# Router products of row tile 1 moved behind the last output-projection tile, and those of tiles 3 and 4 put together behind the last transposes

## The chip, the core and the metric

The kernel runs on one core of one Trainium2 chip. The time is the device time of one execution in microseconds, given as the median of three runs. The core's engines work side by side and hand work to each other through semaphores: TensorE (PE, with weight loads shown as PEld), VectorE (DVE), ScalarE (ACT), GpSimd (POOL) and SyncE (SP). The last two here mostly issue transfers (DMA).

## What is computed

Two layers of a trunk for 640 rows of 1024 numbers: 128 context rows and 512 latent rows, that is five row tiles of 128. Each layer has two kinds of attention, an output projection, and then a mixture of 16 experts. The part that matters here stands between the output projection and the experts:

```python
mixed = (jax.nn.sigmoid(g_a) * y_a + jax.nn.sigmoid(g_b) * y_b) @ lp['w_out']
x = x + gt1 * mixed
h2 = rms_norm(x, lp['g_norm2']) * (1 + sc2) + sh2
x = x + gt2 * moe(h2, lp['w_router'], lp['b_router'], lp['w_gate'], lp['w_up'], lp['w_down'])
```

`moe` first takes `h @ w_router` (1024 by 16), from which each row gets its group, its two experts and their weights. Which rows go to which expert is known only after this, so the gathers of rows and weights for the experts wait for it.

## The kernel before

Every engine has its own program, written out by hand in the order in which it runs. Nothing is scheduled at build time, so the order of the statements is the order on the engine. All of it runs once for each of the two layers (l = 0, 1).

**The stretch that the change touches.** The output projection has two column halves. The second half, ("w_out", 1), runs tile by tile (`project_by_tile`, L1924): row tile t takes four weight units of six products each, 24 products of 128x512 in all, and after each tile `w_out_behind(t)` (L2150) puts small work between two tiles. For each row tile there is a chain over three engines:

- DVE, `residual(1, t)` (L1599, L1601): the sum of tile t times its gate, added to x. It waits for tile t's last product.
- ACT squares the row (L933) and takes the root (L938), DVE finishes the inverse root (L1318 to L1326) and makes the normed and modulated row `hrow` (L1286, L1288). The end of L1288 is the signal `h_ready`.
- PE, `h2_transposes(t)` (L2145): waits for `h_ready`, then eight 128x128 transposes (recorded at L1873) in two groups of four, into two buffers of PSUM that take turns.
- ACT, `mid_evac(t)` (L940): copies both groups into `h2T[t % 2]` (L924). There are two such buffers, so for t >= 2 it waits for the router of tile t - 2.
- PE, `router(t)` (L2136): eight products of the transposed rows with `wr`, 128x16 each (L2141, two records each, "x16"), in plain f32. It waits for `mid_evac(t)`.

After the router of tile 4, ACT takes one tanh over the scores of all five tiles (L1148). DVE then works out the groups and ranks until `member` is written (L1638). PE adds up positions with it (L2173, L2175), DVE computes slots up to `inv_i` (L1700), and with that POOL can issue the first gather of rows (`xg`, L792), and the expert stage begins.

**Work that fills gaps on PE.** `keep_busy(n, bank)` (L1787) is n products of 128x256 whose result nobody reads. `fill_pair(p, n)` (L1858) is `head_pair(p)`, which computes part p of the next layer's modulation (eight recorded products of 32x512 at L1854), and in layer 1, where there is no next layer, `keep_busy(n, 1)` in its place.

**SP's queue.** Parts 3 to 7 of the modulation weights (two transfers of 512 KB each, L589) are loaded in order, in three buffer pairs in turn. Part p >= 3 waits until PE has used part p - 3. Ahead of part 6 stands the transfer of x to memory (`x_spill`, L652, 2560 KB). Behind part 7 SP waits for the end of that transfer and for `etab` from DVE, and only then issues the experts' weights (L647). In layer 1 the modulation loads are left out, and `x_spill` waits only for the last `residual`.

Of the kernel before, what the change touches and what calls it, by code (L numbers as in the profile page):

```python
# [27 lines left out]
NT = 5  # L28
# [109 lines left out]
def program(nc, w_stream, w_gu, w_dn, x_in, c_cols, params, b_mod2, vecs, g_norm2, da_kc, da_vc, na_kc, na_vc, na_bias,  # L138
# [3 lines left out]
    with ctx:  # L142
# [1643 lines left out]
        def _(pe):  # L1786
            def keep_busy(n, bank):  # L1787
                for _ in range(n):
                    pe.matmul(ps[:, bank, 0:4 * HD], ident[:], rope_c[:].rearrange("p a b -> p (a b)"), start=True, stop=True)  # L1789
# [36 lines left out]
            for l in range(DEPTH):  # L1826
# [17 lines left out]
                def head_pair(p):  # L1844
                    if l + 1 == DEPTH:
                        return
                    b = p % 3
                    if p == 0:
                        pe.wait_ge(sg_ready.sem, sg_ready.at(l, N_GATES - 1))
                    pe.wait_ge(h_loaded[b].sem, h_loaded[b].at(l, p // 3))  # L1850
                    for i in range(2):
                        for j in range(2):
                            row = 64 * i + 32 * j
                            ins = pe.matmul(ps[row:row + 32, 7, :], c_act[:, p, :], raw_h[p][i][:, j, :],  # L1854
                                            start=(p == 0), stop=(p == KC - 1))
                    ins.then_inc(h_used[b].sem, 1)

                def fill_pair(p, n):  # L1858
                    head_pair(p)
                    if l + 1 == DEPTH:  # L1860
                        keep_busy(n, 1)

                def transposes(key, srcs):

                    n = TR_NO[key]
                    if n >= 2:
                        before, split = TR[n - 2]
                        if split:
                            pe.wait_ge(tr_dve.sem, tr_dve.at(l, TR_SPLIT_NO[before]))
                        else:  # L1870
                            pe.wait_ge(tr_act.sem, tr_act.at(l, n - 2))
                    for j, src in enumerate(srcs):
                        ins = pe.transpose(ps[:, 5 + n % 2, j * P:(j + 1) * P], src, ident[:])  # L1873
                    ins.then_inc(tr_done.sem, 1)

                def blocks(ap, n=4):
                    return [ap[:, j * P:(j + 1) * P] for j in range(n)]
# [7 lines left out]
                def bank_free(kind, t):  # L1885

                    b = PJ.index(kind)
                    if b > 0:
                        pb = PJ[b - 1]
                        if pb in PJ_ACT:  # L1890
                            pe.wait_ge(pj_act.sem, pj_act.at(l, PJ_ACT.index(pb) * NT + t))
                        else:
                            pe.wait_ge(pj_dve.sem, pj_dve.at(l, PJ_DVE.index(pb) * NT + t))

                def unit_tile(out, u, k, nq, t, src_hi, src_lo):

                    s = uslot[u]
                    cs = slice(t * P, (t + 1) * P)
                    for j in range(2):
                        kc = 2 * k + j  # L1900
                        ins = pass3(out, src_hi[:, kc, cs], src_lo[:, kc, cs], hi[s][:, j, :], lo[s][:, j, :],
                                    kc == 0, kc == 2 * nq - 1)
                    return ins

                def project(kind, src_hi, src_lo, before_tile=None, after_unit=None):

                    nq = KQ[kind[0]]
                    for k in range(nq):
                        u = FIRST[kind] + k
                        s = uslot[u]  # L1910
                        pe.wait_ge(is_lo.sem, is_lo.at(l, SPLIT_NO["u", u]))
                        for t in range(NT):
                            if k == 0:
                                bank_free(kind, t)
                            if before_tile is not None:
                                before_tile(k, t)
                            ins = unit_tile(ps[:, t, :], u, k, nq, t, src_hi, src_lo)
                            if k == nq - 1 and t < NT - 1:
                                ins.then_inc(pj_done.sem, 1)
                        ins.then_inc(used[s].sem, 1)  # L1920
                        if after_unit is not None:
                            after_unit(k)

                def project_by_tile(kind, src_hi, src_lo, after_tile, before_unit=None):  # L1924

                    nq = KQ[kind[0]]
                    for t in range(NT):
                        bank_free(kind, t)
                        for k in range(nq):
                            u = FIRST[kind] + k  # L1930
                            s = uslot[u]
                            if before_unit is not None:
                                before_unit(k, t)
                            if t == 0:
                                pe.wait_ge(is_lo.sem, is_lo.at(l, SPLIT_NO["u", u]))
                            ins = unit_tile(ps[:, t, :], u, k, nq, t, src_hi, src_lo)
                            if t == NT - 1:
                                ins.then_inc(used[s].sem, 1)
                            elif k == nq - 1:
                                ins.then_inc(pj_done.sem, 1)  # L1940
                        after_tile(t)
# [194 lines left out]
                def router(t):  # L2136
                    if t == 0:
                        pe.wait_ge(pj_dve.sem, pj_dve.at(l, PJ_DVE.index(("w_out", 1)) * NT))
                    pe.wait_ge(tr_act.sem, tr_act.at(l, TR_NO[("h2", t, 1)]))
                    for k in range(KC):  # L2140
                        ins = pe.matmul(ps[:, 0, t * N_EXP:(t + 1) * N_EXP], h2T[t % 2][:, k, :], wr[:, k, :],  # L2141
                                        start=(k == 0), stop=(k == KC - 1))
                    ins.then_inc(rt_done.sem, 1)

                def h2_transposes(t):  # L2145
                    pe.wait_ge(h_ready.sem, h_ready.at(l, t))
                    for j in range(2):
                        transposes(("h2", t, j), blocks(hrow[:, t, 512 * j:512 * j + 512]))

                def w_out_behind(t):  # L2150
                    if t >= 2:
                        router(t - 2)
                    if t >= 1:
                        h2_transposes(t - 1)

                project(("w_out", 0), hT_hi, hT_lo, before_tile=m_split,
                        after_unit=lambda k: head_pair(k // 2) if k % 2 else None)
                project_by_tile(("w_out", 1), hT_hi, hT_lo, w_out_behind)
                fill_pair(2, 2)
                keep_busy(1, 1)  # L2160
                router(NT - 2)
                keep_busy(1, 1)
                h2_transposes(NT - 1)
                keep_busy(1, 1)
                router(NT - 1)
                fill_pair(3, 2)
                keep_busy(5, 1)

                pe.wait_ge(member_ready.sem, member_ready.at(l, 0))
                for t in range(NT + 1):  # L2170
# [229 lines left out]
```

## Time and profile before

| | |
|---|---|
| median of three runs | 1669.17 us (1662.9 to 1676.27) |
| profiled execution | 1663.05 us, its span 1661.3 us |
| granted TensorE clock, mean | 0.978 |
| TensorE busy | 1546.9 us, 93% of the span, 8180 products |
| VectorE busy | 899.8 us, 54% |
| ScalarE busy | 700.4 us, 42% |
| GpSimd busy | 297.8 us, 18% |
| chain that ended last, by engine | PE 81%, DMA 7%, DVE 6%, issue 2%, ACT 2% |

Each digit in the next lines is the busy share (or the granted clock) of one fortieth of the span, 41.5 us, in tenths. The stretch of the change is the 14th and 15th digit (layer 0, around 590 us) and the 34th (layer 1, around 1400 us).

```profile
PE   4999999999999989999779999999999999899992
DVE  1566664446555662455576656553465556345554
PEclk9999999999999999999989999999999999999996
DMA  8541205534375379999835512354345253799847
```

The profiled execution is 6 us below the median of the three runs; the difference lies inside the spread of those runs.

### The profile page before, as it was taken

Reading aid. Unit: us, or ns where it says so; the run is one execution under the profiler, and the core shown is the slowest. Engines: PE = TensorE matmul, PEld = TensorE weight load, DVE = VectorE, ACT = ScalarE, POOL = GpSimd, SP = SyncE. Lnnn points to the kernel's source line nnn. Section 1 sums busy time; section 2 is a strip of 40 time slices with the busy share of each in tenths; the row PEclk is TensorE's granted clock in tenths of the full one; section 3 lists DMA queues with packets and bytes.
Section 4 is the critical chain, followed back from the end, with each engine's and each line's share of the span. In section 5 each row is a group of like instructions: output and inputs, shape, how many; then the busy total and the mean of one; then the engine's idle time right before and its main releaser. Section 6 shows DMA issues by size and latency. Waiting matters only on the chain.

```text
span 1661.3 us, 21787 instructions
## 1 busy us (share of the span) xinstructions
PE 1546.9 (93%) x8180; PEld 1107.5 (67%) x8180; DVE 899.8 (54%) x1723; ACT 700.4 (42%) x1335; POOL 297.8 (18%) x321
## 2 busy tenths in 40 slices
PE   4999999999999989999779999999999999899992
PEld 2677777777787855555457777777777878555561
DVE  1566664446555662455576656553465556345554
ACT  4543554435422313445554455534454132144550
POOL 1001000011101014565200010000111010346540
PEclk9999999999999999999989999999999999999996
DMA  8541205534375379999835512354345253799847
GB/s 341 208 151 58 77 26 188 187 108 155 107 247 201 154 268 402 395 401 349 302 144 203 197 39 77 111 188 133 115 153 196 95 203 127 283 418 364 330 142 286
DMA packets 92376, 337.55 MB, mean 203 GB/s; under 512 B 20960, under 2 KB 21024, under 8 KB 89328
## 3 DMA queue, kind: packets, MB, share of 16 engines
q1 hardware_dynamic: 53136, 197.68, 32.7%
q0 software_dynamic: 38992, 135.86, 22.0%
q10 hardware_dynamic: 144, 2.62, 0.4%
q8 instruction: 65, 1.06, 0.3%
q14 instruction: 39, 0.32, 0.1%
HBM read 351.22 MB, written 47.35 MB: 240 GB/s over the span
## 4 chain that ended last, share of the span: by engine, by line
PE 81%; DMA 7%; DVE 6%; issue 2%; ACT 2%; SPq 1%; POOL 1%; POOLq 0%; ACTq 0%; DVEq 0%
PE ps L1881 17%; PE ps L1883 17%; PE ps L1882 17%; PE ps L1873 5%; PE ps L2211 5%; DMA xg<-h_d,inv_i 3%; PE ps L2260 3%; PE ps L2033 3%; PE ps L2015 2%; PE ps L1840 2%; PE ps L2093 2%; PE ps L2194 2%; PE ps L2227 2%; PE ps L1789 1%; PE ps L2067 1%
## 5 line engine op out<-in xcount | busy, mean ns | idle before, releaser
L1881 PE MATMUL ps<-hi,hT_hi 128*128 128x512 f32 x960 | 393.7, 410 | 6.0 <-ACT o_a L1091 3.0
L1883 PE MATMUL ps<-hi,hT_lo 128*128 128x512 f32 x960 | 377.4, 393 | 0.0
L1882 PE MATMUL ps<-lo,hT_hi 128*128 128x512 f32 x960 | 377.0, 393 | 0.0
L1881 PEld LDWEIGHTS ps<-hi,hT_hi 128*128 128x128 f32 x960 | 182.3, 190 | 64.4 <-issue 20.8
L1883 PEld LDWEIGHTS ps<-hi,hT_lo 128*128 128x128 f32 x960 | 181.7, 189 | 40.1
L1882 PEld LDWEIGHTS ps<-lo,hT_hi 128*128 128x128 f32 x960 | 182.7, 190 | 32.5
L887 ACT ACTIVATE hi<-raw 128x1024 fp32r<-128x1024 f32 x106 | 108.4, 1054 | 136.6 <-DMA raw<-w_stream 136.6
L1233 DVE TENSOR_TENSOR lo<-raw,hi 128x1024 fp32r<-128x1024 f32 x106 | 127.4, 1221 | 64.0 <-ACT hi L887 63.8
L1712 DVE TENSOR_TENSOR lo<-raw,hi 128x1024 fp32r<-128x1024 f32 x96 | 112.8, 1222 | 39.1 <-ACT hi L1158 39.1
L2211 PE MATMUL ps<-gu_a,xT 128*64 128x512 f32 x256 | 114.9, 602 | 6.2 <-DMA gu_b<-w_gu,eidx 6.2
L2211 PE MATMUL ps<-gu_b,xT 128*64 128x512 f32 x256 | 115.0, 603 | 0.0
L1158 ACT ACTIVATE hi<-raw 128x1024 fp32r<-128x1024 f32 x96 | 95.5, 1055 | 5.0 <-PE ps L1883 5.0
L1068 ACT ACTIVATE e_da<-ps,neg_m 128x640 f32<-128x640 f32 (+1 forms) x80 | 55.9, 704 | 71.4 <-DVE neg_m L1490 71.3
L1490 DVE TENSOR_REDUCE neg_m<-ps 128x1 f32<-128x640 f32 (+1 forms) x80 | 53.7, 713 | 56.5 <-PE ps L2022 38.3
L1755 DVE TENSOR_TENSOR hid<-ps,silu_g 128x256 f32<-128x256 f32 x36 | 15.3, 425 | 126.4 <-ACT silu_g L1184 125.5
L2211 PEld LDWEIGHTS ps<-gu_a,xT 128*64 128x64 f32 x256 | 34.1, 138 | 73.0 <-issue 73.0
L1184 ACT ACTIVATE silu_g<-ps 128x256 f32<-128x256 f32 x36 | 13.8, 383 | 132.6 <-PE ps L1883 60.9
L1348 DVE TENSOR_REDUCE ssum<-sq 128x8 f32<-128x512 f32 x40 | 27.3, 685 | 78.0 <-ACT stg L985 78.0
L984 ACT ACTIVATE sq<-ps 128x512 f32<-128x512 f32 x40 | 23.9, 598 | 105.0 <-PE ps L1883 105.0
L924 ACT ACTIVATE pT_na<-ps 128x384 f32<-128x384 f32 (+1 forms) x80 | 31.8, 447 | 78.4 <-PE ps L1873 78.4
L827 POOL DMA_INDIRECT ye_d<-ysb,row_i x36 | 50.7, 1409 | 63.2 <-DVE ysb L1729 54.6
L1789 PE MATMUL ps<-rope_c,ident 128*128 128x256 f32 x184 | 51.0, 429 | 10.4 <-DMA y<-ye_d 10.4
(312 smaller groups left out, 2884.4 us busy)
## 6 DMA issues: line engine op xcount, KB each, us to landing
raw<-w_stream SPq DMA_DIRECT2D x112, 512.0 KB, 4.1
raw<-w_gu SPq DMA_DIRECT2D x80, 512.0 KB, 9.5
raw_m<-w_stream SPq DMA_DIRECT2D x68, 512.0 KB, 5.4
raw<-w_dn SPq DMA_DIRECT2D x40, 512.0 KB, 8.2
bias_na<-na_bias POOLq DMA_DIRECT2D x32, 384.0 KB, 3.3
sg<-sg_d POOLq DMA_DIRECT2D x8, 1280.0 KB, 8.9
y<-ye_d SPq DMA_DIRECT2D x20, 512.0 KB, 7.6
raw_p<-w_stream SPq DMA_DIRECT2D x16, 512.0 KB, 16.1
```

What stands on the lines that cost most here:

```text
L887: act.activation(hi[s][:], raw[s][:], ACT.Copy).then_inc(is_hi.sem, 1)
L1068: act.activation(e_da[:, i % 2, m, 0:nk], ps_flat[:, m * 1024:m * 1024 + nk], ACT.Exp, bias=neg_m[:, 2 * (i % 2) + m:2 * (i % 2) + m + 1], ...
L1158: act.activation(hi[k][:], raw[w][:], ACT.Copy).then_inc(is_hi.sem, 1)
L1233: dve.tensor_tensor(lo[s][:], raw[s][:], hi[s][:].bitcast(F32), ALU.subtract).then_inc(is_lo.sem, 1)
L1490: dve.tensor_reduce(neg_m[:, c:c + 1], ps_flat[:, m * 1024:m * 1024 + nk], AX.X, ALU.max, negate=True).then_inc(mx_done.sem, 1)
L1712: dve.tensor_tensor(lo[w][:], raw[w][:], hi[k][:].bitcast(F32), ALU.subtract).then_inc(is_lo.sem, 1)
L1789: pe.matmul(ps[:, bank, 0:4 * HD], ident[:], rope_c[:].rearrange("p a b -> p (a b)"), start=True, stop=True)
L1873: ins = pe.transpose(ps[:, 5 + n % 2, j * P:(j + 1) * P], src, ident[:])
L1881: pe.matmul(out, w_hi, m_hi, start=first, stop=False)
L1882: pe.matmul(out, w_hi, m_lo, start=False, stop=False)
L1883: return pe.matmul(out, w_lo, m_hi, start=False, stop=last)
L2211: ins = pe.matmul(ps[cs, 0, :], xT[:, kc, cs], pair_gu[q % 2][h][:, kc * 512:(kc + 1) * 512], start=(kc == 0), stop=(kc == KC - 1))
```

## The change

`w_out_behind` runs the router of tile 0 behind tile 2, as before, but the router of tile 1 moves from behind tile 3 to behind tile 4, the last. The router of tile 2 stays behind tile 4, but goes from ahead of tile 3's transposes to behind them. After the projection, the transposes of tile 4 come at once, then the routers of tiles 3 and 4, and only then the products of modulation parts 2 and 3. The three single `keep_busy` products between these steps are gone, and the last `keep_busy` has four products in place of five. The same holds in both layers. No other engine's program is changed.

```diff
 def w_out_behind(t):
-    if t >= 2:
-        router(t - 2)
+    if t == NT - 1:
+        router(NT - 4)
+    elif t == 2:
+        router(0)
     if t >= 1:
         h2_transposes(t - 1)
+    if t == NT - 1:
+        router(NT - 3)
...
 project_by_tile(("w_out", 1), hT_hi, hT_lo, w_out_behind)
+h2_transposes(NT - 1)
+router(NT - 2)
+router(NT - 1)
 fill_pair(2, 2)
-keep_busy(1, 1)
-router(NT - 2)
-keep_busy(1, 1)
-h2_transposes(NT - 1)
-keep_busy(1, 1)
-router(NT - 1)
 fill_pair(3, 2)
-keep_busy(5, 1)
+keep_busy(4, 1)
```

On PE in layer 0, what stands around the end of row tile 4 (products of L1881 to L1883; L2141 are routers, h2T_165 and h2T_166 the two buffers of transposed rows, L1873 transposes, L1854 products of a modulation part, L1789 `keep_busy`). Before:

```order
L1883 MATMUL ps<-hi_54,hT_lo 128x512
L2141 MATMUL ps<-wr,h2T_165 128x16 x8
L1873 MATMUL ps<-ident,hrow 128x128 x8
L1854 MATMUL ps<-raw_h_211,c_act 32x512 x2
L1854 MATMUL ps<-raw_h_212,c_act 32x512 x2
L1789 MATMUL ps<-rope_c,ident 128x256
L2141 MATMUL ps<-wr,h2T_166 128x16 x8
L1789 MATMUL ps<-rope_c,ident 128x256
L1873 MATMUL ps<-ident,hrow 128x128 x8
L1789 MATMUL ps<-rope_c,ident 128x256
L2141 MATMUL ps<-wr,h2T_165 128x16 x8
```

and now:

```order
L1883 MATMUL ps<-hi_54,hT_lo 128x512
L2141 MATMUL ps<-wr,h2T_166 128x16 x8
L1873 MATMUL ps<-ident,hrow 128x128 x8
L2141 MATMUL ps<-wr,h2T_165 128x16 x8
L1873 MATMUL ps<-ident,hrow 128x128 x8
L2141 MATMUL ps<-wr,h2T_166 128x16 x8
L2141 MATMUL ps<-wr,h2T_165 128x16 x8
L1854 MATMUL ps<-raw_h_211,c_act 32x512 x2
L1854 MATMUL ps<-raw_h_212,c_act 32x512 x2
```

Behind the last product of tile 4 there are now four routers (tiles 1, 2, 3, 4) and two sets of transposes (tiles 3, 4) in a row, with no modulation or `keep_busy` product among them; part 2 of the modulation has moved behind all of them.

Behind that, up to the first product of the positions (L2175 before, L2176 now), before:

```order
L1854 MATMUL ps<-raw_m_67,c_act 32x512 x2
L1854 MATMUL ps<-raw_m_68,c_act 32x512 x2
L1789 MATMUL ps<-rope_c,ident 128x256 x5
L2175 MATMUL ps<-member,tri 128x16
```

and now, from part 2 on:

```order
L1854 MATMUL ps<-raw_h_212,c_act 32x512 x2
L1854 MATMUL ps<-raw_m_67,c_act 32x512 x2
L1854 MATMUL ps<-raw_m_68,c_act 32x512 x2
L1789 MATMUL ps<-rope_c,ident 128x256 x4
L2176 MATMUL ps<-member,tri 128x16
```

Between the last router and the positions stand two modulation parts and four `keep_busy` products in layer 0, where one part and five such products stood.

## Rows read from the trace of the kernel before

**Rows 1.** Chain of waits, layer 0: start us, us, what.

```profile
578.25 1.69 PE ps L2141 x16
...
586.34 1.69 PE ps L2141 x16
...
588.95 1.00 PE ps L1854 x8
...
590.57 1.69 PE ps L2141 x16
...
592.79 0.45 PE ps L1873 x4
...
594.46 1.97 PE ps L2141 x16
596.46 0.25 ACT score L1148
```

**Rows 2.** Timeline of DVE, both layers: start us, us, line, shapes [idle before].

```profile
583.09 1.22 DVE L1288 TENSOR_TENSOR hrow<-hrow,sh 128x1024 f32<-128x1024 f32 x1
...
586.37 0.69 DVE L1599 TENSOR_TENSOR tmp<-ps,gt 128x512 f32<-128x512 f32 x1 [2.06 <-PE ps L1883]
...
591.16 1.22 DVE L1288 TENSOR_TENSOR hrow<-hrow,sh 128x1024 f32<-128x1024 f32 x1
...
600.16 0.24 DVE L1638 SCALAR_TENSOR_TENSOR member<-rank,goh 128x80 bf16<-128x80 f32 x1
...
1410.21 0.24 DVE L1638 SCALAR_TENSOR_TENSOR member<-rank,goh 128x80 bf16<-128x80 f32 x1
```

**Rows 3.** Timeline of PE behind the last router, both layers.

```profile
597.35 2.43 PE L1789 MATMUL ps<-rope_c,ident 128*128 128x256 f32 x10
600.45 0.18 PE L2175 MATMUL ps<-member,tri 128*128 128x16 bf16 x1 [0.68 <-DVE member L1638]
...
612.13 1.94 PE L1854 MATMUL ps<-raw_h,c_act 128*32 128x512 f32 x8
...
1406.32 4.96 PE L1789 MATMUL ps<-rope_c,ident 128*128 128x256 f32 x14
1411.11 0.17 PE L2175 MATMUL ps<-member,tri 128*128 128x16 bf16 x1
```

**Rows 4.** Timeline of PE's weight loads: eight at full clock, eight at half.

```profile
587.77 0.94 PEld L1873 LDWEIGHTS ps<-ident,hrow 128*128 128x128 f32 x8
...
858.01 1.57 PEld L1799 LDWEIGHTS ps<-ident,y 128*128 128x128 f32 x8 [3.09 <-ACT y L959]
```

**Rows 5.** Windows: us, busy by engine (PE first), then granted clock, DMA share, GB/s.

```profile
1403.50:1407.00 3.50, 3.13 (x23) 2.68 (x22) 0.22 (x1) 1.44 (x4) 0.15 (x1) 1.00 0.64 267
...
1407.50:1410.50 3.00, 3.00 (x9) 2.34 (x8) 2.69 (x11) 0.75 (x2) 0.00 (x0) 0.50 0.00 0
...
685.00:690.00 5.00, 2.99 (x15) 1.15 (x15) 3.77 (x5) 4.53 (x6) 3.16 (x3) 1.00 1.02 414
...
858.00:861.00 3.00, 2.98 (x11) 2.77 (x12) 2.97 (x5) 1.80 (x5) 0.00 (x0) 0.50 0.00 0
```

**Rows 6.** Windows of layer 0 for the transfers, the same columns.

```profile
590.00:594.00 4.00, 4.00 (x30) 3.54 (x30) 2.35 (x2) 2.12 (x4) 0.53 (x1) 1.00 0.64 195
...
594.00:601.00 7.00, 5.95 (x55) 4.39 (x54) 3.63 (x13) 2.13 (x4) 0.00 (x0) 1.00 0.98 399
...
606.00:610.00 4.00, 0.19 (x1) 0.00 (x0) 3.49 (x17) 0.00 (x0) 0.00 (x0) 0.81 0.79 266
...
618.00:621.00 3.00, 2.15 (x14) 1.62 (x13) 0.69 (x1) 0.94 (x2) 0.00 (x0) 1.00 0.29 112
```

**Rows 7.** SP's queue in layer 0: transfer of x, and SP's wait for DVE.

```profile
590.85 0.43 SPq L652 DMA_DIRECT2D x_spill<-x  x1
...
SPq L655 <- DVE etab L1671: 3.4, 1, 3.4
```

**Rows 8.** Source view of L652: landing of the two transfers of x.

```profile
DMA to landing us min/median/max: 7.8/10.3/12.8
```

## Prediction

> **What bounds the kernel now.** I first read the page: TensorE is busy for 93% of the span, and the chain that ended last lies on PE for 81%. The change touches one short stretch in each layer, so I went to the chain of waits there [rows 1]. From row tile 4's last product (586.34 in layer 0, where its next entry, a router, begins) to the tanh of the scores (596.46) it runs over router 2, modulation part 2, router 3, tile 4's transposes and router 4: 10.12 us. Then the timeline of DVE [rows 2]. Tile 4's `residual` starts at 586.37, released by PE, and `hrow` of tile 4 is ready at 591.16 + 1.22 = 592.38, that is 6.04 us after the tile's last product. Nothing on PE can shorten those 6.04 us, and PE fills them with useful and idle-hiding work of about the same length. So two things bound this stretch: when tile 4's products end, and how long PE needs from `hrow` to the end of router 4 (596.46 - 592.38 = 4.08 us).
>
> From the scores on, DVE is the bound: `member` is written at 600.16 + 0.24 = 600.40, 3.94 us after the tanh starts. PE has small products in this time. In layer 0 they end in time (the product of the positions waits 0.68 us for DVE); in layer 1 `member` is ready at 1410.45, but the first product of the positions starts at 1411.11, so PE is 0.66 us late there [rows 2, 3]. The windows show why [rows 5]: in layer 1 the granted clock went from 1.00 (2.4 GHz) to 0.50 (1.2 GHz) right behind router 4, and 14 `keep_busy` records took 4.96 us. Ahead of the fall PE had run transposes, one `keep_busy` product and 16 records of the router, and had hardly been idle: 3.13 us of 3.5 are busy.
>
> **The change part by part.**
>
> *Tile 4 ends earlier.* Router 1 leaves the gap between tiles 3 and 4: 1.69 us, as the row at 578.25 has it [rows 1]. Tile 4's last product then ends at 584.65. DVE is free for tile 4 when `hrow` of tile 3 is done, 583.09 + 1.22 = 584.31 [rows 2], so it is ready 0.34 us ahead, and `hrow` of tile 4 moves the full 1.69 us, to 590.69. ACT's copies for tiles 2 to 4 wait for routers 0 to 2, and these still come ahead of them. This part is a gain of 1.69 us per layer.
>
> *What follows tile 4 on PE.* Router 1, transposes 3, router 2: 1.69 + 0.94 + 1.69 = 4.32 us, done at 588.97. Then PE is idle until 590.69, 1.7 us, where `keep_busy` and part 2 stood. Then transposes 4, router 3, router 4. At full clock that is 0.94 + 1.69 + 1.97 (the last router, with its drain, 594.46 in [rows 1]) = 4.6 us: scores at 595.3, a gain of 1.2 us. The order now puts router 3 behind the transposes, which hides ACT's copy (about one transposes' length), but it lengthens PE's own path from `hrow`.
>
> *The clock.* Between the dense products of tile 4 and part 2 there are now about 10.6 us in which PE runs four routers, two sets of transposes and idles 1.7 us. Before, the same place had part 2 and three `keep_busy` products in it, and even so the clock fell in one of the two layers [rows 5]. A router is 16 weight loads with hardly a column to stream, and the row of 3.13 busy us shows that being busy in this way did not hold the clock. I therefore take it that the clock falls to 0.50 in both layers, ahead of transposes 4 or about there. The price comes from weight loads, which set the pace of both kinds: eight take 0.94 us at full clock and 1.57 us at half [rows 4], 0.196 us each; the clock of the second is that of the window 858 to 861 [rows 5]. Transposes 4 then cost 1.57 us, each router 16 x 0.196 = 3.14 us, and with 0.3 us of drain the path from `hrow` is 8.15 us: scores at 598.8, 2.4 us later than before. The bounds of this term are -1.2 and +2.4 us per layer. I take +2.0, near the half-clock end, since the clock may fall late or come back once within the 10.6 us.
>
> The page "TensorE: Matmul & The Clock Gate" of the Trainium skill (Part 1) has the low clock as the default state and activity of the array as what lifts it, which agrees with the fall behind routers that are counted as busy. Its section "HAM oscillation — how this bites in real kernels" warns of idle gaps; by that rule alone a gap as short as 1.7 us would leave the clock up, and the sum would be the first rival's.
>
> *Up to the positions.* PE now has two parts (1.00 us each) and 4 x 2 records of `keep_busy` at 2.43 / 10 = 0.243 us in layer 0, 3.9 us at full clock, against 3.94 us until `member`. So it just fits at full clock and has no reserve. At half clock it takes twice as long; a part in fact took 1.94 us at 612.13 [rows 3]. In layer 1 the clock came back about 3.4 us after it fell, with PE streaming all the time [rows 5]. With 3.4 us at half clock, 1.7 us of work are left undone: 5.6 us, 1.6 us late in layer 0. In layer 1 it is 8 x 2 = 16 records, also 3.9 us, so 1.6 us late, but 0.66 us of lateness is there already: +0.9 us. Bounds: 0 and +3.4 us in layer 0 (all of it at half clock), -0.66 and +3 us in layer 1.
>
> *SP's queue in layer 0.* Part 2's products end at 589.95 now and would end at 598.8 + 1.94 = 600.8, 10.8 us later, since they are moved behind the transposes and routers. Part 5's loads wait for them, and `x_spill`, issued at 590.85 [rows 7], stands behind part 5, parts 6, 7 and the experts' weights behind that. The transfers so far done in 590 to 601 are 0.64 x 4 + 0.98 x 7 = 9.4 us of full load [rows 6], less one 512 KB store of h2 (1.3 us at 399 GB/s): 8.1 us of transfers move behind 600.8. There is room for 0.21 x 4 + 0.71 x 3 = 3.0 us in the slack of 606 to 610 and 618 to 621 [rows 6], and the need for the weights itself moves by 3.6 us. That leaves 1.5 us of backlog when the expert stage starts, where the transfer engines are full (1.02 at 685, with PE only 2.99 of 5 us busy) [rows 5]. Bounds 0 and 1.5 us; I take 1.0. In layer 1 there are no such loads, and `x_spill` waits for DVE alone: nothing.
>
> *Removed products.* The `keep_busy` products had lain under the 6.04 us of DVE and ACT; without them the time is idle. Their price is the clock, above.
>
> **Sum.** Layer 0: 2.0 + 1.6 + 1.0 = 4.6 us. Layer 1: 2.0 + 0.9 = 2.9 us. Together +7.5 us, 1663.05 + 7.5 = 1670.5 us against the profiled execution. That execution was 6.1 us under the median of three, and the runs to come have a median of their own, so I carry the difference over: 1669.17 + 7.5 = 1676.7, say 1676 us, +0.4%.
>
> **Rivals.**
>
> *The clock stays up.* For it: the clock held over a wait of PE in the window at 685 (2.99 of 5 us busy, clock 1.00), between dense products [rows 5], and it held in layer 0 at 594 to 601 [rows 6]. Against it: the 10.6 us without dense products have no like in the trace. Layer 0: -1.2 us, and part 2 is 6.3 us later, which leaves some 0.4 us of transfers: -0.8 us. Layer 1: -1.2 - 0.66 = -1.9 us. Together -2.7 us: 1666.5 us.
>
> *The transfer of x holds up the experts' weights* (the other side, slower than my forecast and clearly slower than before). SP waits for the end of `x_spill` ahead of the weights. Before, it then still waited 3.4 us for `etab` [rows 7]. Now the transfer is issued 10.8 us later and `etab` comes 3.6 us later, so this reserve is used up and SP is late by 10.8 - 3.6 - 3.4 = 3.8 us if landing takes the 12.8 us of the slower of the two [rows 8]. It decides from a landing over 9.0 us on, and only if the first experts' products then wait for weights. With both other terms at their half-clock value: layer 0 2.4 + 1.6 + 3.8 = 7.8, layer 1 3.3, together +11.1: 1680 us. The shorter landing of 7.8 us speaks against it.
>
> *Layer 0 hides it.* The wait of PE near 685 is for a transfer. If that transfer does not depend on when the stage starts, layer 0's 4.6 us vanish and +2.9 us is left: 1672 us. Against it: transfers there are full from the start of the stage, and their start moves too.
>
> **How the numbers follow.** Main forecast 0.55, clock up 0.2, transfer of x 0.15, layer 0 hidden 0.1. The range must take in all four (1666.5 to 1680), and the spread of runs, from which a median of three can be off by some 4 us: 1663 to 1687. About 1% (16.7 us) is what a measurement of this kernel can tell from no change. None of the cases leaves it; beyond it lie only a sum of upper bounds, or a shift of the runs: slower 0.05, faster 0.03, within 1% 0.92.
>
> **What would show it.** Tile 4's transposes at 1.7 us earlier than now; a clock of 0.50 over routers 3 and 4, and weight loads of 0.196 us in them; scores 2 us later after tile 4's start; a first product of the positions that no longer waits for DVE in layer 0; `x_spill` issued about 11 us later. The forecast is wrong if the clock is 1.00 over router 4 in both layers, if `residual` of tile 4 does not move, or if PE waits for weights in the first expert tile of layer 0.

## The result, and the profile after

The changed kernel takes 1673.07 us (median of 20 runs, 1665.23 to 1679.67), the kernel before 1665.59 us on the same chips (20 runs, 1662.02 to 1676.27). The ratio is 1.0047, 95% interval [1.0034, 1.0060], or +7.8 us (the two medians differ by 7.5): a small loss, within the 1% that the forecast gave 0.92. The sum had said +7.5 us. Its terms did not come out so well, as the rows show.

The profiled execution after took 1671.73 us, its span is 1670.0 us (8.7 more than before) and its mean granted clock 0.970 (0.978 before). The page of the changed kernel, the same lines as before:

```profile
PE   4999999999999979999779999999999999899992
...
DVE  2576664446554752555575656553465555345554
...
PEclk9999999999999979999989999999999998999997
DMA  9541205534366269999835512354345253799847
```

In the clock's row the 15th digit has gone from 9 to 7 and the 34th from 9 to 8: these are the two stretches of the change. TensorE's own busy share hardly moved (only its 15th digit, from 8 to 7). Nor is this execution an exception: the mean granted clock of the 20 runs of the changed kernel lies between 0.968 and 0.973, that of 35 runs of the kernel before between 0.973 and 0.981. The windows of after there (engines in the order PE, PEld, DVE, ACT, POOL, then granted clock, DMA share, GB/s) answer to [rows 5, 6]:

```profile
584.50:590.00 5.50, 4.02 (x37) 3.92 (x36) 4.24 (x9) 3.38 (x7) 0.93 (x2) 1.00 0.26 100
590.00:604.00 14.00, 13.69 (x60) 10.41 (x61) 3.88 (x14) 2.92 (x5) 0.53 (x1) 0.51 0.25 86
1401.00:1406.50 5.50, 4.00 (x37) 3.90 (x36) 4.23 (x9) 3.38 (x7) 0.42 (x1) 0.97 0.93 393
1406.50:1419.00 12.50, 12.20 (x49) 11.49 (x50) 3.22 (x11) 2.92 (x5) 0.53 (x1) 0.50 0.30 122
```

The first row of each pair holds routers 1 and 2 and the transposes of tile 3, with 1.5 us idle, and the clock is still 1.00, or 0.97. It fell to 0.50 (1.2 GHz) at 590.38 in layer 0 and at 1406.17 in layer 1, around the end of PE's wait for `hrow` of tile 4, and stayed there for 13.7 us, through the transposes, routers 3 and 4 and what follows. The timeline of PE says what that costs; it answers to [rows 1, 3]. Layer 0 first, then layer 1:

```profile
584.05 1.85 PE L2141 MATMUL ps<-wr,h2T 128*128 128x16 f32 x16
585.75 1.07 PE L1873 MATMUL ps<-ident,hrow 128*128 128x128 f32 x8
586.66 1.86 PE L2141 MATMUL ps<-wr,h2T 128*128 128x16 f32 x16
590.31 1.93 PE L1873 MATMUL ps<-ident,hrow 128*128 128x128 f32 x8 [1.79 <-DVE hrow L1288]
592.04 6.85 PE L2141 MATMUL ps<-wr,h2T 128*128 128x16 f32 x32
598.82 1.94 PE L1854 MATMUL ps<-raw_h,c_act 128*32 128x512 f32 x8
600.52 1.93 PE L1854 MATMUL ps<-raw_m,c_act 128*32 128x512 f32 x8
602.39 2.79 PE L1789 MATMUL ps<-rope_c,ident 128*128 128x256 f32 x8
605.02 0.17 PE L2176 MATMUL ps<-member,tri 128*128 128x16 bf16 x1
```

```profile
1406.80 1.97 PE L1873 MATMUL ps<-ident,hrow 128*128 128x128 f32 x8 [1.80 <-DVE hrow L1288]
1408.56 6.85 PE L2141 MATMUL ps<-wr,h2T 128*128 128x16 f32 x32
1415.24 5.96 PE L1789 MATMUL ps<-rope_c,ident 128*128 128x256 f32 x16
1421.04 0.17 PE L2176 MATMUL ps<-member,tri 128*128 128x16 bf16 x1
```

The gap that the forecast placed ahead of the transposes of tile 4 is there: 1.79 and 1.80 us, forecast 1.7. Eight transposes then take 592.04 - 590.31 = 1.73 us from start to start, and two routers 598.82 - 592.04 = 6.78 us, 0.212 us a product. The timeline of DVE, which answers to [rows 2]:

```profile
584.25 0.69 DVE L1599 TENSOR_TENSOR tmp<-ps,gt 128x512 f32<-128x512 f32 x1 [0.32 <-PE ps L1883]
...
589.03 1.22 DVE L1288 TENSOR_TENSOR hrow<-hrow,sh 128x1024 f32<-128x1024 f32 x1
599.19 0.24 DVE L1629 SCALAR_TENSOR_TENSOR sel<-score,b_router_sb 128x80 f32<-128x80 f32 x1 [8.94 <-ACT score L1148]
...
602.62 0.24 DVE L1638 SCALAR_TENSOR_TENSOR member<-rank,goh 128x80 bf16<-128x80 f32 x1
...
605.77 0.41 DVE L1648 TENSOR_TENSOR nb<-ps,rc 128x240 f32<-128x240 f32 x1 [2.61 <-PE ps L2174]
```

`residual` of tile 4 (L1599) comes 2.12 us earlier than in [rows 2]; DVE ran 0.38 us ahead before the stretch already, so 1.74 us are the change's. DVE then stands idle for 8.94 us until the scores. `member` is ready at 602.86 and the positions' first product starts at 605.02, 2.16 us late. In layer 1 it is 1.66 us late, 0.66 before.

Both traces laid side by side, as the start of the same DVE instruction after less before, and with the offset at the head of each stretch (-0.38 and +5.94 us) taken off:

| | layer 0 | forecast | layer 1 | forecast |
|---|---|---|---|---|
| tile 4's `residual` | -1.74 | -1.69 | -1.76 | -1.69 |
| scores (`sel`, L1629) | +2.85 | +2.0 | +2.99 | +2.0 |
| positions (L1648) | +4.93 | +3.6 | +3.99 | +2.9 |
| first expert's `hid` (L1755) | +6.07 | +4.6 | +3.65 | +2.9 |

The stretches lose 6.07 + 3.65 = 9.7 us, the span 8.7. The offset falls between them, to 3.93 us at 763: before, the clock fell once at 755 among the experts, and after it did not. It grows again by the head of layer 1 and ends at +8.7.

Last, SP's queue in layer 0, from its timeline, its waits and the source view of L652, which answer to [rows 7, 8]:

```profile
601.66 0.43 SPq L652 DMA_DIRECT2D x_spill<-x  x1
...
SPq L655 <- DVE etab L1671: 2.6, 1, 2.6
SPq L642 <- DMA x_spill<-x: 1.8, 1, 1.8
...
DMA to landing us min/median/max: 9.6/10.4/11.1
```

`x_spill` is issued 10.8 us later, as forecast. SP now waits 1.8 us for its landing behind 2.6 us for `etab`, where it had waited for `etab` alone.

### The profile page after: what moved, and what is told of

It is laid out like the page before. It is cut to its first block, busy times and chain, and to the rows that moved or that the text cites. A ratio compares the mean times of both kernels' runs of the same rounds, so it can differ in the third digit from the quotient of the medians.

```text
span 1670.0 us, 21755 instructions
## 1 busy us (share of the span) xinstructions
PE 1554.7 (93%) x8164; PEld 1114.8 (67%) x8164; DVE 899.5 (54%) x1723; ACT 700.6 (42%) x1335; POOL 297.8 (18%) x321
## 4 chain that ended last, share of the span: by engine, by line
PE 81%; DMA 7%; DVE 6%; issue 2%; ACT 2%; SPq 1%; POOL 1%; POOLq 0%; DVEq 0%; ACTq 0%
PE ps L1881 17%; PE ps L1883 17%; PE ps L1882 16%; PE ps L1873 5%; PE ps L2212 5%; DMA xg<-h_d,inv_i 3%; PE ps L2261 3%; PE ps L2033 3%; PE ps L2015 2%; PE ps L1840 2%; PE ps L2093 2%; PE ps L2195 2%; PE ps L2228 2%; PE ps L1789 1%; PE ps L2067 1%
## 5 line engine op out<-in xcount | busy, mean ns | idle before, releaser
L1881 PE MATMUL ps<-hi,hT_hi 128*128 128x512 f32 x960 | 394.2, 411 | 6.0 <-ACT o_a L1091 3.0
L1883 PE MATMUL ps<-hi,hT_lo 128*128 128x512 f32 x960 | 378.3, 394 | 0.0
L1881 PEld LDWEIGHTS ps<-hi,hT_hi 128*128 128x128 f32 x960 | 182.9, 190 | 64.6 <-issue 19.1
L1883 PEld LDWEIGHTS ps<-hi,hT_lo 128*128 128x128 f32 x960 | 182.3, 190 | 40.4
L1755 DVE TENSOR_TENSOR hid<-ps,silu_g 128x256 f32<-128x256 f32 x36 | 15.3, 424 | 124.1 <-ACT silu_g L1184 107.3
L792 POOL DMA_INDIRECT xg<-h_d,inv_i x36 | 36.0, 1000 | 134.2 <-PE ps L2195 76.9
```

Of the source, the lines that this page charges most:

```text
L1881: pe.matmul(out, w_hi, m_hi, start=first, stop=False)
L1883: return pe.matmul(out, w_lo, m_hi, start=False, stop=last)
```

## The experiments

Theory: the loss is the clock. With no product of a modulation part and no `keep_busy` (the dense products, from here on) in the stretch, TensorE's clock falls and the path from `hrow` to the scores doubles. Rivals: the new order alone makes the path longer; the moved transfers cost the time; the late positions do. In this table "scores" is the time from the start of tile 0's `residual` (L1599, at 557.53 before the change) to `sel` (L1629) in layers 0 and 1, a stretch that spans everything moved; where an expectation speaks of the residual of tile 1, it is this one, the first of the five. "Late" is how long after `member` the positions' first product starts. Both are from one profiled execution of each kernel, the ratio from 6 to 20 runs. The last column is the granted clock of whole executions, as the mean over those runs (for the kernel before, over 35).

| kernel | scores | late | ratio to before | clock of the runs |
|---|---|---|---|---|
| before | 39.19, 39.08 | 0.06, 0.66 | 1 | 0.9766 |
| changed | 42.03, 42.10 | 2.16, 1.66 | 1.0047 [1.0034, 1.0060] | 0.9700 |
| e1_keep_in_gap | 41.18, 38.04 | 1.29, 1.09 | 1.0009 [0.9993, 1.0026] | 0.9747 |
| e2_part2_in_gap | 39.48, 38.96 | 0.56, 0.06 | 1.0023 [1.0006, 1.0041] | 0.9713 |
| e3_router1_back | 43.81, 43.81 | 0.96, 1.91 | 1.0078 [1.0056, 1.0100] | 0.9685 |
| e4_before_no_keep | 40.68, 39.88 | 0.82, 1.52 | 1.0020 [1.0001, 1.0039] | 0.9734 |
| e5_order_kept | 41.63, 37.99 | 0.54, 0.06 | 1.0010 [0.9990, 1.0029] | 0.9735 |
| e6_spill_first | 42.09, 42.09 | 2.46, 1.82 | 1.0046 [1.0028, 1.0063] | 0.9692 |
| e7_short_tail | 42.08, 42.08 | 0.06, 0.06 | 1.0057 [1.0034, 1.0081] | 0.9676 |
| e8_keep_between | 38.90, 38.91 | 0.06, 1.09 | 1.0021 [1.0002, 1.0039] | 0.9767 |
| e9_between_fill | 38.93, 38.90 | 0.06, 0.06 | 1.0015 [0.9998, 1.0032] | 0.9757 |
| e10_router1_only | 45.87, 38.90 | 1.73, 0.66 | 1.0012 [0.9987, 1.0037] | 0.9745 |

### Dense products in the gap (e1, e2)

```diff
+keep_busy(4, 1)              # e1;  e2: fill_pair(2, 2), taken from below
 h2_transposes(NT - 1)
 router(NT - 2)
```

> The changed kernel with four keep_busy products (1.7 us) put in PE's wait ahead of tile 4's transposes, in both layers; nothing else differs. Clock theory: the clock is 1.00 over routers 3 and 4 (or falls only behind them), these two take 3.4 to 3.7 us instead of 6.6, scores come some 3.9 us earlier than in the changed kernel, and the whole is 1 to 3 us under the kernel before (ratio 0.998 to 1.000). Rival, the order itself (router 3 behind the transposes, parts 2 and 3 together behind router 4) costs the time: no change from the changed kernel, ratio 1.004 to 1.006.

> The changed kernel with fill_pair(2, 2) moved ahead of tile 4's transposes (part 2 of the modulation in layer 0, two keep_busy products in layer 1), so PE's wait is 0.8 to 0.9 us instead of 1.8. Clock theory: clock 1.00 over routers 3 and 4 in most cases. Transfer theory: x_spill is issued at about 589, not 601, so the first gather lands in about 6 us, not 7. PE's work between router 4 and the positions is 1.0 us shorter, so PE is in time for member. All three together: 2 to 4 us under the kernel before (ratio 0.9975 to 0.999). If only the transfers cost time: about 1.2 us better than the changed kernel, ratio 1.004.

In e1 four products that compute nothing went where PE had been idle. The ratio fell from 1.0047 to 1.0009, and the two intervals do not overlap; the gain of up to 0.2% over the kernel before that I expected is not seen. Its timeline of PE, layer 0 and layer 1:

```profile
588.27 3.76 PE L1789 MATMUL ps<-rope_c,ident 128*128 128x256 f32 x8
591.83 1.92 PE L1873 MATMUL ps<-ident,hrow 128*128 128x128 f32 x8
593.53 3.77 PE L2141 MATMUL ps<-wr,h2T 128*128 128x16 f32 x32
```

```profile
1402.22 1.97 PE L1789 MATMUL ps<-rope_c,ident 128*128 128x256 f32 x8
1404.18 1.09 PE L1873 MATMUL ps<-ident,hrow 128*128 128x128 f32 x8
1405.11 3.64 PE L2141 MATMUL ps<-wr,h2T 128*128 128x16 f32 x32
```

The same 32 router products take 3.6 to 3.8 us here and 6.85 in the changed kernel. In layer 1 the clock stayed at 1.00 throughout and the scores came after 38.04 us, 1.04 us sooner than before the change: this is the first rival's case, and it gains. In layer 0 the same code found the clock fallen at 586.95, ahead of the inserted products, which so took 3.76 us instead of 1.97; it came back for the routers. e2 puts useful products there. Its profiled execution, in which the clock was at 0.50 for 6.8 us in each layer, was the fastest of its twelve runs (1656.08 us, mean clock 0.978); the other eleven have 0.969 to 0.973, as the changed kernel has. So part 2 alone mostly did not hold the clock, and the table's scores for e2 flatter it. Its ratio, 1.0023, misses the 0.9975 to 0.999 that I expected, and its interval overlaps the changed kernel's.

### Router 1 back in its place (e3)

```diff
-                    if t == NT - 1:
+                    if t == NT - 2:
                         router(NT - 4)
```

> The changed kernel with router 1 put back behind tile 3, the rest as changed. Tile 4 ends 1.7 us later. Clock theory: PE's wait ahead of tile 4's transposes grows to 3.4 us, the clock still falls, and the time is 1.7 us per layer above the changed kernel: ratio 1.0065 against the kernel before. Rival, it is the fourth router in the tail that brings the clock down: clock 1.00 and a time near the kernel before (ratio 1.000).

Tile 4's `residual` is 28.83 us behind tile 0's again, as before the change (27.1 with router 1 moved), and everything else of the change stays. The scores come 43.81 us after tile 0's `residual`, 1.7 to 1.8 us later than in the changed kernel, in both layers. The timeline of PE of e3:

```profile
591.33 1.97 PE L1873 MATMUL ps<-ident,hrow 128*128 128x128 f32 x8 [3.54 <-DVE hrow L1288]
593.09 6.85 PE L2141 MATMUL ps<-wr,h2T 128*128 128x16 f32 x32
```

The idle gap is 3.54 us, the changed kernel's 1.79 plus a router. So the move of router 1 is worth its 1.74 us where `hrow` of tile 4 is waited for, and what loses is the rest of the change. The ratio, 1.0078, is 0.0031 above the changed kernel's, 5.2 us; the two scores account for 3.5 of it, though the two intervals overlap slightly.

### The kernel before, without its three single products (e4)

```diff
 fill_pair(2, 2)
-keep_busy(1, 1)
 router(NT - 2)
-keep_busy(1, 1)
 h2_transposes(NT - 1)
-keep_busy(1, 1)
 router(NT - 1)
```

> The kernel before without its three single keep_busy products between router 2 and router 4; the order of all else is as before. Clock theory: the clock falls ahead of or at router 4 in layer 1 at least (there only two keep_busy products are left between the routers), router 4 takes 3.3 us there, and the whole is 1 to 4 us slower (ratio 1.001 to 1.0025). Rival, those products only fill time: same or up to 1 us faster (tile 4's transposes no longer wait 0.4 us behind one), ratio 0.9995 to 1.000.

The clock fell at 594.26 and at 1403.21, ahead of router 4's end, where before it had held to there; scores 1.49 and 0.80 us later, ratio 1.0020. Three products worth 1.5 us of PE time are thus part of what holds the scores. By the medians their removal alone is under half of the change's loss. The trace may show too little here, since the profiled execution (1662.57 us, clock 0.977) was the fastest of twelve, which have 0.9734 in the mean.

### The order of before, and router 1 moved (e5, e10)

Both have the changed `w_out_behind`. e10 has the tail of the kernel before to the letter; e5 has this one:

```diff
-h2_transposes(NT - 1)
-router(NT - 2)
-router(NT - 1)
 fill_pair(2, 2)
+router(NT - 2)
+h2_transposes(NT - 1)
+keep_busy(1, 1)
+router(NT - 1)
 fill_pair(3, 2)
-keep_busy(4, 1)
+keep_busy(3, 1)
```

> Router 1 stays behind tile 4 as in the changed kernel, but part 2, router 3, tile 4's transposes, one keep_busy product and router 4 follow in the order of the kernel before, and three keep_busy products stand at the end. PE has 7.0 us of work for the 6.04 us until hrow of tile 4. Clock theory: the clock stays at 1.00 until router 4 in most cases; scores 10.7 to 11.0 us after tile 4's residual starts, that is 1.2 us per layer earlier than before, PE in time for member: 2 to 4 us under the kernel before (ratio 0.9975 to 0.999). Rival, router 1 in the tail lets the clock fall whatever stands between: ratio over 1.001.

> Router of tile 1 and transposes of tile 3 placed as in the changed kernel, the tail after the last output-projection product exactly as in the kernel before (with its single dense products and router 3 ahead of the transposes of tile 4). Theory (the loss of the change comes from its tail, the move of router 1 alone brings tile 4's residual some 1.7 us forward per layer): with the clock up to the last router as before, the last scores come 37.5 to 38.5 us after the residual of tile 1 and the ratio is 0.998 to 1.000. Rival (packing the routers and transposes behind the last products lets the clock fall here too): the scores come 40 us or more after that residual in at least one layer, and the ratio is 1.001 to 1.004.

Neither can be told from the kernel before (1.0010 and 1.0012, both intervals hold 1), and neither shows the gain that I expected. e5's interval lies below the changed kernel's, and in e3 the loss stays with router 1 put back: so it comes mostly from the tail. Router 1's move alone, which shows a gain of 1.7 us at `residual`, brings nothing measurable. e10 does not free it of the clock, though: in layer 0 and by the ratio e10 came out as its rival said. In both kernels layer 1 kept the clock up to router 4 and layer 0 lost it. The windows of e10 show the same part of the program in each (columns as above):

```profile
584.50:588.00 3.50, 3.50 (x34) 3.50 (x32) 2.15 (x7) 1.67 (x5) 1.09 (x2) 0.97 0.40 157
588.00:592.00 4.00, 4.00 (x18) 2.30 (x19) 2.60 (x3) 1.71 (x3) 0.53 (x1) 0.50 0.00 0
...
1404.60:1408.10 3.50, 3.50 (x35) 3.50 (x33) 2.16 (x7) 1.68 (x5) 0.53 (x1) 1.00 0.73 301
1408.10:1412.10 4.00, 4.00 (x32) 3.85 (x32) 2.59 (x3) 1.71 (x3) 0.53 (x1) 1.00 1.01 430
```

PE was busy without a pause in all four, behind two routers and a set of transposes, and yet in layer 0 the clock fell and stayed at 0.50 for 20.5 us, part 2 and the single products notwithstanding: scores after 45.87 us. In layer 1 they came after 38.90. That profiled execution took 1674.11 us where the kernel's median is 1666.99 and its runs spread from 1660.78 to 1680.41, more than those of any other kernel here. These runs fall into two groups: five have a mean clock of 0.969 to 0.972 and took 1671.7 to 1680.4 us, seven have 0.975 to 0.979 and took 1660.8 to 1667.1. I expected 37.5 to 38.5 us with the clock up; 38.90 says that with PE busy all the way hardly anything is left to gain, since router 1's 1.7 us are then done later by the same engine on the same path.

### The transfer of x, and the positions (e6, e7)

```diff
-                    if p == 6:          # e6
+                    if p == 5:
```

```diff
-fill_pair(3, 2)                       # e7
-keep_busy(4, 1)
+fill_pair(3, 0)
```

> The changed kernel with the transfer of x issued ahead of modulation part 5 on SP, no longer behind PE's part 2 products. Transfer theory: x_spill is issued at about 588, not 601.7; the first gather of layer 0 lands in 6 us instead of 7.1 and SP no longer waits 1.8 us for x_spill; the clock and the scores are as in the changed kernel. About 1 us faster than it: ratio 1.0035 to 1.0045. If the late transfers cost nothing: ratio 1.0047. If they cost more than the stretch shows: 1.003 or less.

> The changed kernel without the four last keep_busy products and without the two of fill_pair(3), so that less stands between router 4 and the positions: parts 2 and 3 in layer 0, two keep_busy products in layer 1. Lateness theory: the scores come as late as in the changed kernel, but the positions start with member (late by 0.3 us at most, not 2.2 and 1.7), 3 to 3.5 us less in all: ratio 1.0025 to 1.003. Rival, the lateness is hidden by the first gather: ratio 1.0047 as before, or the clock is then at half in more of what follows and takes part of it back.

e6 issues `x_spill` at 586.9, ahead of part 5's loads. SP's wait for its landing is gone and that for `etab` is 3.4 us again, as in [rows 7]. From the positions to the first gathered tile's transposes it is 18.9 us, as before the change (18.9), against 20.0 in the changed kernel: this is the transfer term, 1.1 us. The ratio is 1.0046, so the term is real at that place and too small to be seen in the total.

e7 cuts the work between the scores and the positions (`fill_pair(3, 0)` is part 3 in layer 0 and nothing in layer 1). The positions are in time in both layers, 2.1 and 1.6 us earlier than in the changed kernel, but the ratio did not fall (1.0057; I expected 1.0025 to 1.0030, a miss). The trace shows half of the reason, in the timeline and the waits of SP:

```profile
602.73 0.18 PE L2175 MATMUL ps<-member,tri 128*128 128x16 bf16 x1 [0.46 <-DVE member L1638]
...
623.82 1.09 PE L2194 MATMUL ps<-ident,xg 128*128 128x128 f32 x8 [1.96 <-DMA xg<-h_d,inv_i]
...
SPq L642 <- DMA x_spill<-x: 4.2, 1, 4.2
```

The transposes of the first gathered rows, counted from tile 4's `residual`, come 1.0 and 1.1 us earlier only; PE waits 1.96 us for the gather where it had waited 1.37. For the rest, the clock of the runs fits the second rival of the expectation, a clock that is low in more of what follows: its mean is 0.9676, the lowest of all kernels here, against 0.9700 in the changed kernel. No run separates the two, and a cost of the late positions in the total is not shown.

### Dense products between all the steps (e8, e9)

```diff
+                    if t == NT - 1: keep_busy(1, 1)
                     if t >= 1:
                         h2_transposes(t - 1)
                     if t == NT - 1:
+                        keep_busy(1, 1)
                         router(NT - 3)
...
+keep_busy(2, 1)               # e9: fill_pair(2, 2), taken from below; its last keep_busy is 3
 h2_transposes(NT - 1)
+keep_busy(1, 1)
 router(NT - 2)
+keep_busy(1, 1)
 router(NT - 1)
```

> The changed kernel with six keep_busy products more between tile 4 and router 4 (one ahead of transposes 3, one ahead of router 2, two in PE's wait, one ahead of router 3, one ahead of router 4). PE does 2.6 us more there. Clock theory: the clock is 1.00 until the end of router 4 in both layers, scores come 11.5 us after tile 4's residual starts instead of 15.0, and the time is within 2 us of the kernel before (ratio 0.999 to 1.001). Rival, PE's path through the routers is simply too long: each product adds to it, scores at 15.5 us or later, ratio 1.005 to 1.006.

> The changed kernel with part 2 of the pair table ahead of the transposes of tile 4, so that TensorE has its work in place of the 1.8 us wait, and one dense product between each two of: transposes 3, router 2, transposes 4, router 3, router 4 (the last stretch of fillers is one shorter). Theory (the clock decides when the scores come): the granted clock stays 1.00 until the last router in both layers, VectorE takes the last scores 37.9 to 39 us after the residual of tile 1 (39.1 and 39.2 before the change, 42.0 and 42.1 after it) and the ratio is 0.998 to 1.001. Rival (the order of router 3 and the transposes alone decides): the scores come as in the changed kernel and the ratio is 1.003 to 1.005.

Here the routers stay as close together as the change wants them and only the clock is treated. The windows of e8, layer 0 and layer 1:

```profile
585.00:598.00 13.00, 13.00 (x109) 11.39 (x107) 5.66 (x12) 5.81 (x11) 1.62 (x3) 1.00 0.21 84
1398.00:1411.00 13.00, 13.00 (x99) 12.16 (x98) 5.58 (x12) 5.47 (x11) 1.06 (x2) 0.98 0.68 284
```

The clock is 1.00 to the end of router 4 in both layers, and PE has six products more to do, yet the scores come 3.13 and 3.19 us earlier than in the changed kernel. That is the whole loss at the scores, and it falls with the order of routers and transposes left as the change made it: the rival of the order is out there. The clock of its runs, 0.9767, is that of the kernel before. Its ratio is not: 1.0021 misses the expected 0.999 to 1.001, and its interval still meets the changed kernel's. What is left is no longer the clock. Part of it is that part 2 and `x_spill` (issued at 598.62) still come late in e8: from the positions to the first gathered tile's transposes it is 20.2 us in layer 0, against 18.9 before. e9, which moves part 2 back up (19.6 us there), has the positions in time in both layers as well and is level with before (1.0015, its interval just holds 1 and lies below the changed kernel's). It does not beat the kernel before, and misses the 0.998 to 1.001 that I expected: with the added products PE is busy from end to end again, and the scores come 0.2 to 0.3 us sooner than before the change and no more.

## Why the prediction came out as it did

**Tile 4 ends earlier: right.** Forecast 1.69 us, measured 1.74 and 1.76, and e3 takes it back by itself.

**The gap ahead of the transposes: right.** Forecast 1.7 us, measured 1.79 and 1.80.

**The clock: right in kind, mis-sized.** It fell in both layers at the transposes of tile 4, and the term "scores +2.0 us" came out +2.85 and +2.99, above even the bound of 2.4. The step that failed is the price of a weight load. I divided the extent of eight loads, 1.57 us, by eight; but that group stood behind a wait, and its first two loads start only 0.065 us apart (858.01 and 858.08 in the trace of before). From the third on they start 0.213 us apart, as the loads of routers 3 and 4 do in the changed kernel. By the rows of PE it is 0.212 us a product, so a pair of routers costs 6.78 us and not 6.28, the transposes 1.73 and not 1.57. The path from `hrow` (590.25) to ACT's tanh was 8.67 us where the sum had 8.15. The discount from 2.4 to 2.0, for a clock that might fall late or come back, was wrong too: it was 0.50 for all of the path, in both layers.

The Trainium skill ("TensorE: Matmul & The Clock Gate", "LDWEIGHTS (loading the stationary operand)") has a load's time go with its number of columns at a set rate, which gives an estimate of 107 ns for 128 columns. At full clock the trace agrees: a router of 16 is 1.70 us from start to start (584.05 to 585.75), 0.106 us each, and its single loads start 0.112 us apart. At half clock they start 0.213 us apart.

**The positions: right in kind, mis-sized in layer 0.** Forecast 1.6 us late there, measured 2.16, since the clock came back (604.04) 5.1 us behind ACT's tanh and not 3.4. In layer 1 the forecast of +0.9 us met +1.00. The thought that this lateness adds in full to the total is not borne out: in e7 half of it was hidden by the gather, and no gain showed in the ratio.

**The transfers: right at their place.** Forecast 1.0 us, and 1.1 by e6 at the place where it would show, issued 10.8 us later as said. That it costs anything in the total is not shown.

**Layer totals and the sum.** 4.6 + 2.9 = 7.5 us forecast, 6.07 + 3.65 = 9.7 measured at the first experts, 8.7 in the profiled spans, 7.8 by the ratio. The terms were too small by 2.2 us, and 1 us came back between and behind the stretches, where single falls of the clock among the experts lie elsewhere than before. The closeness of 7.5 and 7.8 is partly luck, since a scores term that was too small met a total into which not all of the terms went; and the span of one profiled execution, of a kernel whose runs spread by 14 us, says little on single microseconds of the whole.

**The rivals.** *The clock stays up* did not happen, but e1 and e5 showed its scores in one layer each, 1.0 to 1.1 us sooner than before, near its -1.2. The Trainium skill ("TensorE: Matmul & The Clock Gate", "HAM oscillation — how this bites in real kernels") warns of idle gaps, and its rule, taken alone, would have left the clock up over a gap of 1.8 us. The trace disagrees: the clock fell at that gap in both layers, and in e10 with no gap at all. *The transfer of x holds up the weights* had its mechanism half right: landing took 9.6 and 11.1 us, over the 9.0 from which it decides, and SP was held 1.8 us; but no first expert's product waited for weights, and e6, which takes the wait away, has the same ratio. *Layer 0 hides it* fell: the offset behind the full transfers, at 695 us, was still +5.95 us.

**The likely median.** 1676 us was forecast by carrying +7.5 over to a median of three, 1669.17. Over 20 runs the kernel before has 1665.59, 3.6 us lower and inside the 4 us that were allowed for; this base is the whole of the miss of 2.9 us.

## To carry to other kernels

Before gathering small products into one block, ask what holds TensorE's clock there: the dense products that fill a wait of another engine may be worth more than the wait they hide. Price the block at both clocks, by the distance from one instruction to the next inside a long row, never by the extent of a short group behind a wait divided by its count. Compare the clock of the profiled execution with that of the other runs before reading much into one trace. And where the engine is busy all the way, moving a step behind the wait only moves its cost: look for the stretch from the last unmoved event to the result, as with the scores here, before counting an earlier start as a gain.

## What was not expected of the hardware

Router 1, the transposes of tile 3 and router 2, one after another without a pause, kept the clock at 1.00 in one layer, and in the other it fell before router 2 had ended (e10, at 587.79; e1, at 586.95). What decides this was not settled: it is not idle time just ahead, as e10 had none. In this stretch the fallen state lasted from 3.4 us (layer 1 of before) to 20.5 us (layer 0 of e10), so a dense product behind such a block comes too late and itself runs at half speed, as in e1's layer 0, where four of them took 3.76 us in place of 1.97. The runs of e10, in two groups by clock and time, say that one kernel also goes either way from run to run. A single profile shows one such draw; the ratios and clocks over six runs and more are what the comparison of these kernels rests on, and where their intervals overlap they give no order.
